# A decoder block on Trainium2: the normed tokens are turned by DMA instead of by TensorE and VectorE

## The edit

A chunk's turn is one DMA from `hb` to `hTo` or `hTh`, issued from SyncE's list, where the loads of `xt` are issued too. Each waits for the chunk's `hb` and for the landing of the turn before it. The eight TensorE transposes, the VectorE copy and the PSUM bank of each chunk go. What waited for the copy, or for the transposes to have read `hb`, waits for the DMA.

```diff
         def second():
             n = self.number("p0b")
-            part = Part("p0b", i=n, t0=ci, halo=halo)
-            self.bank(part)
-            self.parts.append(part)
-            (self.halo_at if halo else self.own_at)[ci] = n + 1
-            self.release(part.banks[0], "hT_ok", n + 1)
+            self.parts.append(Part("p0b", i=n, t0=ci, halo=halo))
+            (self.halo_at if halo else self.own_at)[ci] = 16 * (n + 1)
...
+            elif part.kind == "p0b":
+                q.wait_ge(S["hb_ok"], i + 1)
+                if i:
+                    q.wait_ge(S["hT_ok"], 16 * i)
+                dst = self.hTh if part.halo else self.hTo
+                nc.sync.dma_start_transpose(out=dst[:, :, part.t0 * 128:(part.t0 + 1) * 128], in_=self.hb[i % NHB][:]).then_inc(
+                    S["hT_ok"], 16)
...
-            if kind == "p0b":
-                q.wait_ge(S["cb_in"], 16)
-                q.wait_ge(S["hb_ok"], i + 1)
-                tv = own(part.banks[0])[:].bitcast(BF16).rearrange("p (k t) -> p k t", k=8)
-                for kc in range(8):
-                    ins = tn.transpose(tv[:, kc, :], self.hb[i % NHB][:, kc * 128:(kc + 1) * 128], self.ident)
-                ins.then_inc(S["tp_mm"], 1)
-            elif kind == "qk1":
+            if kind == "qk1":
...
                 if i >= NHB:
-                    q.wait_ge(S["tp_mm"], i + 1 - NHB)
+                    q.wait_ge(S["hT_ok"], 16 * (i + 1 - NHB))
...
-            elif kind == "p0b":
-                q.wait_ge(S["tp_mm"], i + 1)
-                tv = self.bank[part.banks[0][0]][:].bitcast(BF16).rearrange("p (k t) -> p k t", k=8)
-                dst = self.hTh if part.halo else self.hTo
-                ve.tensor_copy(dst[:, :, part.t0 * 128:(part.t0 + 1) * 128], tv).then_inc(S["hT_ok"], 1)
...
                 if part.step == 3:
-                    q.wait_ge(S["hb_ok"], 2 * NCH)
+                    q.wait_ge(S["hT_ok"], 16 * 2 * NCH)
```

More of the change, by code:

```diff
@@ L547 @@
 COMPUTE_SEMS = (
-    "p0_ssq", "p0_ln", "p0_rstd", "hb_ok", "tp_mm", "hT_ok",
+    "p0_ssq", "p0_ln", "p0_rstd", "hb_ok", "hT_ok",
     "qk_mm", "sq_ok", "ss_mm", "ln_ok", "rs_ok", "qk_ok",
@@ L787, in tensor_program @@
                 ps2 = own(part.banks[1])
+                q.wait_ge(S["cb_in"], 16)
                 tn.matmul(ps2[:, 0:part.n], self.bdones, self.sq[i % NSQ][:, 0:part.n], start=True, stop=True).then_inc(
```

## The program it belongs to

```python
h = rmsnorm(x, norm_g)                           # x: (4, 4096, 1024) float32
proj = einsum('bsd,dn->bsn', h, w_in)            # 1024 -> 10240 columns
a_u, a_v, a_gate, b_qkv, b_gate, g_a, g_b = split(proj)
ya = (gmlp_sgu(a_u, a_v, ...) * silu(a_gate)) @ w_oa
# attention with (window, dilation) = (128, 1), (512, 4), (2048, 16)
yb = (dilated_mixture(b_qkv, ...) * silu(b_gate)) @ w_ob
x = x + (sigmoid(g_a) * ya + sigmoid(g_b) * yb) @ w_out
```

## Baseline

| What | Value |
|---|---|
| Time, median of 3 runs | 1065.46 us (1064.57 to 1125.9) |
| Profiled execution, its own time | 1066.88 us |
| Its span, slowest core | 1064.9 us (cores: 1053.9 to 1064.9) |
| TensorE matmul busy | 952.2 us, 89% |
| VectorE busy | 602.6 us, 57% |
| ScalarE busy | 526.9 us, 49% |
| DMA | 62.52 MB moved |
| Share of the span on the chain that ended last | TensorE 70%, ScalarE 10%, VectorE 8%, DMA 5% |

### Profiler output for the unedited kernel

How to read it: one execution, slowest core, us unless ns; L and a number is a source line. 1 busy time by engine, 2 the same in 40 slices (tenths; PEclk the granted TensorE clock), 3 DMA queues, 4 the chain that set the end, 5 groups by cost and what they waited for, 6 DMA issues and landing times.

```text
span 1064.9 us, 20423 instructions; the slowest of 8 cores (1053.9 to 1064.9 us)
## 1 busy us (share of the span) xinstructions
PE 952.2 (89%) x7264; PEld 538.6 (51%) x7264; DVE 602.6 (57%) x894; ACT 526.9 (49%) x946; POOL 162.2 (15%) x161
## 2 busy tenths in 40 slices
PE   2658779998899988999889979899999999999998
PEld 1326364674566745666456834444444444444343
DVE  6736795566676666766667866766553222222243
ACT  5645876658676586765867465643332121221100
POOL 2000000010000100000010000025454333342100
PEclk9779989999899998999989989999999999999999
DMA  9943531122312223112047100004465833342197
GB/s 244 213 102 60 100 90 10 12 21 22 30 14 20 23 19 31 16 16 25 9 56 80 21 17 1 1 2 40 39 56 64 85 35 35 35 43 28 65 294 274
DMA packets 101616, 62.52 MB, mean 59 GB/s; under 512 B 88720, under 2 KB 92816, under 8 KB 101520
## 3 DMA queue, kind: packets, MB, share of 16 engines
q0 software_dynamic: 91728, 26.61, 26.9%
q1 hardware_dynamic: 7344, 25.71, 7.1%
q10 hardware_dynamic: 2448, 8.91, 2.9%
HBM read 79.44 MB, written 8.39 MB: 82 GB/s over the span
## 4 chain that ended last, share of the span: by engine, by line
PE 70%; ACT 10%; DVE 8%; issue 6%; DMA 5%; ACTq 0%; POOL 0%; DVEq 0%; POOLq 0%; SPq 0%
PE pb L889 16%; PE pb L782 13%; PE pb L801 12%; PE pb L875 10%; PE pb L897 5%; DMA wr<-w_in 4%; PE pb L856 4%; ACT lr L934 3%; PE pb L828 3%; PE pb L836 3%; PE pb L813 2%; ACT lr L937 1%; DVE hb L1018 1%; DMA xt<-xh 1%; DVE kT L1034 1%
## 5 line engine op out<-in xcount | busy, mean ns | idle before, releaser
L782 PE MATMUL pb<-hTo,wr 128*128 128x512 bf16 x768 | 190.5, 394 | 12.0 <-DVE hTo L1024 9.1
L730 POOL DMA_DIRECT2D wr<-w_in x72 | 63.8, 896 | 523.2 <-PE pb L801 337.8
L927 ACT ACTIVATE sq<-pb 128x512 bf16<-128x512 f32 (+1 forms) x120 | 69.9, 585 | 121.2 <-PE pb L782 120.6
L943 ACT ACTIVATE E<-pb 128x512 bf16<-128x512 f32 x192 | 102.7, 589 | 37.2 <-PE pb L813 37.0
L782 PEld LDWEIGHTS pb<-hTo,wr 128*128 128x128 bf16 x768 | 73.2, 101 | 94.3 <-issue 24.5
L801 PE MATMUL pb<-wr,hTo 128*128 128x128 bf16 x1536 | 114.4, 229 | 2.6 <-DVE acc L1070 2.4
L889 PE MATMUL pb<-hTo,wr 128*128 128x512 bf16 x512 | 115.8, 379 | 0.5 <-DMA wr<-w_in 0.5
L875 PE MATMUL pb<-hTo,wr 128*128 128x512 bf16 x512 | 112.4, 382 | 0.0
L801 PEld LDWEIGHTS pb<-wr,hTo 128*128 128x128 bf16 x1536 | 103.7, 123 | 8.8 <-issue 5.8
L1154 DVE SCALAR_TENSOR_TENSOR m<-ta,pb 128x512 f32<-128x512 f32 x32 | 22.0, 688 | 143.3 <-PE pb L889 125.4
L1034 DVE SCALAR_TENSOR_TENSOR kT<-pb,cf,lr 128x512 bf16<-128x512 f32 (+1 forms) x72 | 70.8, 983 | 55.1 <-ACT lr L937 54.9
(11 more groups left out here) (83 smaller groups left out, 1325.1 us busy)
## 6 DMA issues: line engine op xcount, KB each, us to landing
wr<-w_in POOLq DMA_DIRECT2D x72, 256.0 KB, 7.5
xt<-xh SPq DMA_DIRECT2D x16, 512.0 KB, 4.0
xf<-xo ACTq DMA_DIRECT2D x16, 512.0 KB, 5.9
out<-ot SPq DMA_DIRECT2D x16, 512.0 KB, 5.5
xt<-xo SPq DMA_DIRECT2D x12, 512.0 KB, 9.4
xtx<-xo SPq DMA_DIRECT2D x4, 512.0 KB, 12.3
Wv<-w_in POOLq DMA_DIRECT2D x2, 1024.0 KB, 15.0
wr<-w_oa POOLq DMA_DIRECT2D x8, 256.0 KB, 9.2
```

What stands on the lines that cost most here:

```text
L730: gp.dma_start(out=self.wr[part.slot][:, 0:part.rows, :], in_=w3(part.source, part.col, 128)).then_inc(self.w_in[part.slot], 16)
L782: ins = tn.matmul(ps[:, 0:part.n], w[:, kc, :], src[:, kc, part.t0:part.t0 + part.n], start=(kc == 0), stop=(kc == 7))
L927: sc.activation(self.sq[i % NSQ][:, 0:part.n], self.bank[part.banks[0][0]][:, 0:part.n], AF.Square).then_inc(S["sq_ok"], 1)
L943: sc.activation(self.E[i % NE][:, h].rearrange("p b c q -> p (b c q)"), self.bank[part.banks[h][0]][:], AF.Exp, scale=8.0).then_inc(S["ex_ ...
```

## Timing with the edit

New time over old: 1.0706, so slower.

The change made the kernel slower: 1139.6 us (median of 4 runs, 1137.8 to 1141.9) against 1064.7 us, a ratio of 1.0706 with a 95% interval of 1.0692 to 1.0719, or 75 us. Some executions fall into a slower state whatever the kernel, so each time from here on is the median of the others, while the texts that were put on record take all runs (1096.7 us where this text has 1094.9). The loss lies ahead of the third attention step. The first lines are the answers to the earlier trace rows: the instructions that turn the chunks, on the queue of SyncE (SPq), with the ns of one issue and the first and last start in us.

The account below looks back on a forecast made before the run. The prediction took the serial chain of 32 single DMA turns at 5.75 us to bound the first part: the halo ends at 202 us instead of 164, adding some 37 us, hence 1102 us, range 1055 to 1170.

Parts of the forecast that it names:

- The loads set the pace up to 60 us and the DMA engines are full: First 60 us: loads set the pace, DMA share 1.16 and 0.97, TensorE busy for half of each stretch.
- the sum: First part: own chunks end at 18 + 16 x 5.75 = 110 us, halo at 202, adding some 37 us.
- A turn takes 5.75 us, between 4.0 and 7.5, taken from plain loads of tokens and weights: Each 256 KB transposing DMA: 5.75 us, midway between 4.0 for 512 KB plain rows and 7.5 for 256 KB weights.
- So the turns form a chain, and the own chunks end at 110 us, the halo at 202: 32 DMAs, one at a time: own chunks end at 110 us instead of 62, the halo at 202 instead of 164.
- The third step's keys need all of the halo, so its end sets the end: Third attention step: its keys wait for the halo at 202 us; other work would end at 199, so the chain decides.
- Slowness ends at a turn of 3 us or less, which would give 1051 us: Strongest way to the other side: own chunks stay paced by loads, 13 us of halo transposes are saved, time 1051.
- The halo's 13 us of transposes would be saved: First two steps: rid of the halo's half, 13 us, of the 25.4 us of TensorE transposes removed.

## Review

### Why the prediction was right about the sign and wrong about the size

The main cause of the slowdown is the order of SyncE's list. A turn, the DMA that transposes a chunk of 128 tokens, waits there for the chunk's hb (the normed chunk), and the load of a later chunk stands behind it. For most of the halo part, after the core's own chunks, only one chunk is then under way, at about 9 us a chunk: load 4 to 5 us, sum and norm, the issue of the turn, next load. The kernel before, with that wait for hb alone added to the list and no transposing DMA at all, took 1113.5 us, 47 of the 75 us; its own chunks were already 16 us late. The changed kernel with the loads moved ahead of the turns took 1094.9 us, 45 us less. The second cause is that the turns go one at a time: with the loads ahead, up to four turns in flight took another 22 us off, to 1073.1 us. Of the last 11 us, to the 1062.1 us with own chunks turned by TensorE, the cause is open: the turns' share of the DMA engines, or their longer issue with several in flight.

The forecast was 1102 us with a range of 1055 to 1170; 1139.6 us lies within it, and slower by over 2% was the likeliest case. The rise of 37 us that it gave is just under half of the 75 measured. Point by point:

- *The loads set the pace up to 60 us and the DMA engines are full.* Right, and it cost the first turns more than the sum had for each. The first two own turns took 13.2 and 10.1 us in that stretch, from issue to landing.
- *A turn takes 5.75 us, between 4.0 and 7.5, taken from plain loads of tokens and weights.* Too long: 3.6 us in the median for own chunks and 3.1 us for the halo's, below the whole range.
- *So the turns form a chain, and the own chunks end at 110 us, the halo at 202.* This step failed. The prediction said that the turns stand "in a list that also issues the loads", and then charged nothing for it: the loads were taken to keep their lead. The own chunks ended at about 95 us, earlier than forecast. The halo ended at 243, because there a chunk costs a whole round of the loop, 9.4 us in the mean from 141 to 235 us, and not the turn's 3.1. In the halo part SyncE's wait for a turn's landing was 2 us in all. With the loads ahead, as the sum took them to be, the halo ended at 202 us, the very figure of the sum, and the kernel took 1094.9 us against the forecast's 1102. That the figure is the same is in part luck: the own chunks ended 12 us earlier there than in the sum, and the halo took 12 us longer.
- *The third step's keys need all of the halo, so its end sets the end.* Right: the halo ended 78 us later and the kernel 75 us.
- *Slowness ends at a turn of 3 us or less, which would give 1051 us.* Wrong. The halo's turn took 3.1 us, and yet the halo took 148 us (95 to 243) where it had taken 102. With fast turns and no lead for the loads, the loop stays: taking the turn away altogether, with its wait for hb kept, leaves 1113.5 us.
- *The halo's 13 us of transposes would be saved.* Mostly not, as far as it was tried. With the loads ahead and only halo chunks turned by DMA, one at a time, the kernel took 1062.1 us, 4 us less than before (ratio 0.9959, 0.9944 to 0.9974); there the last turns of the halo stood in a row and ended at 163.3 us, against 164.7 for the copies before.

The Trainium skill ("DMA: Bandwidth & Descriptors", section "Silent corruption: two transposing streams in flight at once") asks for a wait between transposing DMAs of different streams, and counts the DMA transposes issued from SyncE as one stream. All of these are issued by SyncE, so that rule doesn't ask for the wait that the change has. No run here has a second stream that would try the rule. The runs price the wait: 10 us in the changed order, 22 us with the loads ahead.

### What to carry to other kernels

A DMA that waits for a computed tile is a wait in the list of the engine that issues it, and everything behind it in the list waits too. Before moving work to such a list, write out the list and ask what each prefetch now stands behind; then cost the loop from load to load, not the new instruction. Adding just the wait to the old kernel measures this, before any of the rest is written: here it alone cost 47 us.

### What the runs showed of the hardware that was not expected

A turn is short from issue to landing but dear for the DMA engines. SyncE's queue of DMAs (queue, kind: packets, MB, share of 16 engines' span) had before

```profile
q1 hardware_dynamic: 7344, 25.71, 7.1%
```

and after the change

```profile
q1 hardware_dynamic: 41136, 34.10, 12.5%
```

The difference is 33792 packets and 8.39 MB for 32 turns, 256 KB each. In engine time it is 0.125 x 16 x 1138.5 - 0.071 x 16 x 1064.9 = 1067 us, or 33 us a turn: 2.1 us of all sixteen engines. That is 127 us of one engine per MB, where the plain transfers of the queue, between the chip's memory and SBUF, took 1210 / 25.71 = 47. The Trainium skill ("Advanced Engine Details and Errata", section "X-Bar Transpose (TRN2)") says that transposing DMAs are as fast as regular ones; by these two rows they took 2.7 times as much of the engines per byte. The factor is rough: by the queue's share in the runs with the loads ahead (14.0% of 1096.5 us with one turn at a time, 12.9% of 1071.2 us with up to four in flight) it is 3.2 and 2.5.

A turn's issue is dear as well: 1.22 us of SyncE's queue at the least, where a load took 0.33 us in the kernel before. With the loads ahead and up to four turns in flight its median for own chunks was 2.3 us and its longest 6.5 us (ns of one issue, min/median/max):

```profile
L705 SPq DMA_DIRECT2D xt<-xh x16: 327/328/1918, 46.0 to 148.1; - x16
...
L719 SPq DMA_TRANSPOSE hTo<-hb x16: 1217/2330/6530, 12.2 to 71.4; - x16
```

Full engines alone don't explain the long issues: with one turn in flight and the engines' share at 1.43, those from 20 to 40 us took 1.22 us. In an order that lets the loads wait, this issue is part of every round.
